# The last output tile of a 15-stage kernel in two halves, without the loads behind the end, and the gate's read-out ahead of the rotation

## The edit

Three things are changed. (1) In stage 14 the tiles m = 0 to 6 stay as they are, and m = 7 is made by a new function, `last_in_halves`: TensorE waits for all three weight tiles, then makes columns 0 to 255 over all 22 blocks into bank 3, signals, and makes columns 256 to 511 into bank 4. These are 132 matmuls of 256 columns. Ahead of it TensorE waits for `read_out` 200. VectorE reads each half out in an operation of its own, and SyncE stores each half in a DMA of its own. (2) SyncE no longer loads the three tiles beyond the 289, and ScalarE no longer converts them (`ahead=1`). (3) In stage 4, VectorE reads the gate out behind `head_var` and ahead of `head_newton` and the rotation of the same slot; it waits for the same counts as before.

```diff
-            for n in range(n_tiles // RING * RING, n_tiles + AHEAD):
+            for n in range(n_tiles // RING * RING, n_tiles):
                 sp.wait_ge(lo_landed[n % RING], 16 * (n // RING))
                 sp.dma_start(w_raw[:, n % RING, :], weights[n % N_TILES]).then_inc(landed[n % RING], 16)
-            for m in range(KC):
+            for m in range(KC - 1):
                 sp.wait_ge(read_out, READ0[LAST] + m + 1)
                 sp.dma_start(out[:, m:m + 1, :], X[:, m:m + 1, :]).then_inc(stored, 16)
-            sp.wait_ge(stored, 16 * KC)
+            for n in range(2):
+                at = slice(S // 2 * n, S // 2 * (n + 1))
+                sp.wait_ge(read_out, READ0[LAST] + KC + n)
+                sp.dma_start(out[:, KC - 1:KC, at], X[:, KC - 1:KC, at]).then_inc(stored, 16)
+            sp.wait_ge(stored, 16 * (KC + 1))
...
-            adds_to_x(3, None, None, squared=False)
+            adds_to_x(3, None, None, squared=False, ahead=1)
...
+                    if j == GATE_TILE:
+                        dve.wait_ge(read_out, k.at(read_out))
+                        dve.wait_ge(tile_done, k.at(tile_done, 1))
+                        dve.tensor_tensor(at_SG[:, c % 2, :], ps[:, slot_bank(j), :], rx[:, :], ALU.mult).then_inc(read_out, 1)
                     if j - 1 in SUM_SLOT:
                         head_newton()
...
-                    if j == GATE_TILE:
-                        dve.wait_ge(read_out, k.at(read_out, -1))
-                        dve.wait_ge(tile_done, k.at(tile_done))
-                        dve.tensor_tensor(at_SG[:, c % 2, :], ps[:, slot_bank(j), :], rx[:, :], ALU.mult).then_inc(read_out, 1)
-                    elif j in V_TILES[1:]:
+                    if j in V_TILES[1:]:
...
-            adds_to_x(3, 0.5, None, None, None, squared=False)
+            adds_to_x(3, 0.5, None, None, None, squared=False, tiles=KC - 1)
+            for n in range(2):
+                at = slice(S // 2 * n, S // 2 * (n + 1))
+                dve.wait_ge(tile_done, sum(TILES) - 2 + n)
+                dve.scalar_tensor_tensor(X[:, KC - 1, at], ps[:, (KC - 1) % 4 + n, at], 0.5, X[:, KC - 1, at], ALU.mult,
+                                         ALU.add).then_inc(read_out, 1)
...
+            def last_in_halves(m):
+                slots = [(k.n["tile"] + n) % RING for n in range(3)]
+                k.up("tile", 3)
+                for u in slots:
+                    pe.wait_ge(lo_landed[u], k.up(lo_landed[u], 16))
+                for n in range(2):
+                    at = slice(S // 2 * n, S // 2 * (n + 1))
+                    for b in range(FF):
+                        u, w = slots[b // KC], slice(b % KC * P, b % KC * P + P)
+                        wh, wl = w_hi[:, u, w], w_lo[:, u, w].bitcast(F32R)
+                        for q, (a, x) in enumerate(((wh, mid_hi), (wh, mid_lo), (wl, mid_hi))):
+                            mm = pe.matmul(ps[:, m % 4 + n, at], a, x[:, b, at], start=b == 0 and q == 0,
+                                           stop=b == FF - 1 and q == 2)
+                    mm.then_inc(tile_done, 1)
...
-            down(READ0[14], bank_of(TILES0[14] - 2))
+            down(READ0[14], bank_of(TILES0[14] - 2), halves=True)
+            pe.wait_ge(read_out, READ0[15] - 4)
+            last_in_halves(KC - 1)
```

More of the change, by code:

```diff
@@ L68 @@
 TILES0 = [sum(TILES[:n]) for n in range(15)]
-READ0 = [4 + sum(READS[:n]) for n in range(15)]
+READ0 = [4 + sum(READS[:n]) for n in range(16)]
 LAST = 14
@@ L1227, in ple, with adds_to_x @@
                 split_x(KC - 1, 1, hi, lo, gain, order)
-            def adds_to_x(parts, scale, hi, lo, gain, squared=True, between=None, moved=()):
+            def adds_to_x(parts, scale, hi, lo, gain, squared=True, between=None, moved=(), tiles=KC):
                 if squared:
@@ L1240, in aside @@
                         between(u)
-                for u in range(KC):
+                for u in range(tiles):
                     bank = bank_of(k.n["prep"] - AHEAD) if parts == 1 else u % 4
@@ L1891, in ple, with down @@
                 k.up(split_lo, KC)
-            def down(first, last_pair):
-                for m in range(KC):
+            def last_in_halves(m):
[12 more added lines that the diff above has]
+                    mm.then_inc(tile_done, 1)
+            def down(first, last_pair, halves=False):
+                for m in range(KC - halves):
                     pe.wait_ge(read_out, max(first if m // 2 % 2 == last_pair // 2 else first - 1, k.at(read_out, -3)))
```

## What the kernel has to compute

```python
# dilated attention: the gate is the last 512 columns of the input projection
u = h @ w_in
q, k, v, gate = jnp.split(u, [QKV_DIM, 2 * QKV_DIM, 3 * QKV_DIM], axis=-1)
...
y = o.reshape(B, S, ATTN_OUT_DIM) * jax.nn.silu(gate)
return y @ w_out

# second feed-forward, the last thing that is computed; w_down is 2816 x 1024
x = x + 0.5 * swiglu_ffn(x, ffn2_norm[l], ffn2_w_gate[l], ffn2_w_up[l], ffn2_w_down[l])
```

## Where the time went without the edit

| | us |
|---|---|
| median of 3 runs | 1806.8 (1805.18 to 1809.13) |
| profiled execution, as timed | 1804.61 |
| its span, first to last instruction | 1802.6 |
| TensorE busy | 1786.7 (99%) |
| VectorE busy | 899.9 (50%) |
| ScalarE busy | 1132.3 (63%) |
| GpSimd busy | 314.5 (17%) |
| granted TensorE clock, mean | 0.999 of 2.4 GHz |

### Profiler output for the unedited kernel

How to read it: one execution, slowest core, us unless ns; L and a number is a source line. 1 busy time by engine, 2 the same in 40 slices (tenths; PEclk the granted TensorE clock), 3 DMA queues, 4 the chain that set the end, 5 groups by cost and what they waited for, 6 DMA issues and landing times.

```text
span 1802.6 us, 24380 instructions
## 1 busy us (share of the span) xinstructions
PE 1786.7 (99%) x8989; PEld 1417.9 (79%) x8989; DVE 899.9 (50%) x1588; ACT 1132.3 (63%) x1548; POOL 314.5 (17%) x409
## 2 busy tenths in 40 slices
PE   8999999999999999999999999999999999999999
PEld 6887677777777888888888876767777888888887
DVE  6999667756757673222211166696754432222100
ACT  6677768666666776665544475666575666666443
POOL 1222011332322111111111110100101111111110
PEclk9999999999999999999999999999999999999999
DMA  8899688676565787888889966545657888888897
GB/s 250 192 212 198 173 229 198 161 169 148 146 150 130 187 192 188 194 193 180 200 217 230 226 165 149 122 115 136 150 123 185 194 194 196 196 190 193 202 217 189
DMA packets 94040, 328.06 MB, mean 182 GB/s; under 512 B 12416, under 2 KB 12544, under 8 KB 93184
## 3 DMA queue, kind: packets, MB, share of 16 engines
q0 software_dynamic: 47440, 158.36, 47.2%
q1 hardware_dynamic: 43920, 157.57, 27.3%
q10 hardware_dynamic: 2592, 10.94, 1.7%
HBM read 162.45 MB, written 6.29 MB: 94 GB/s over the span
## 4 chain that ended last, share of the span: by engine, by line
PE 82%; DVE 12%; ACT 3%; DMA 1%; issue 1%; ACTq 0%; DVEq 0%; SPq 0%
PE ps L1793 69%; DVE cv_acc L1333 4%; PE ps L1810 3%; DVE tmp L1333 3%; PE ps L1868 2%; PE ps L2073 1%; PE ps L2085 1%; PE ps L2331 1%; DMA w_lo<-w_raw 1%; PE ps L2292 1%; PE ps L2114 1%; PE ps L2376 1%; PE ps L2389 1%; PE ps L2041 1%; PE ps L2236 0%
## 5 line engine op out<-in xcount | busy, mean ns | idle before, releaser
L1793 PE MATMUL ps<-H_hi,w_hi 128*128 128x512 f32 x1256 | 501.6, 399 | 3.4 <-DMA w_lo<-w_raw 3.4
L1793 PE MATMUL ps<-H_hi,w_lo 128*128 128x512 f32 x1256 | 489.2, 389 | 0.0
L1793 PE MATMUL ps<-H_lo,w_hi 128*128 128x512 f32 x1256 | 489.0, 389 | 0.0
L490 POOL DMA_DIRECT2D w_lo<-w_raw x289 | 249.3, 863 | 1362.2 <-ACT w_lo L569 1327.8
L555 ACT ACTIVATE w_hi<-w_raw 128x1024 fp32r<-128x1024 f32 x292 | 306.9, 1051 | 123.6 <-PE ps L1793 110.0
L569 ACT ACTIVATE w_lo<-w_raw 128x1024 fp32r<-128x1024 f32 x292 | 305.1, 1045 | 0.0
L1793 PEld LDWEIGHTS ps<-H_hi,w_hi 128*128 128x128 f32 x1256 | 235.8, 188 | 60.6 <-issue 10.3
L1793 PEld LDWEIGHTS ps<-H_lo,w_hi 128*128 128x128 f32 x1256 | 235.9, 188 | 54.2 <-issue 6.5
L1793 PEld LDWEIGHTS ps<-H_hi,w_lo 128*128 128x128 f32 x1256 | 235.8, 188 | 49.9
L1186 DVE SCALAR_TENSOR_TENSOR X<-ps,X 128x512 f32<-128x512 f32 (+1 forms) x36 | 27.0, 750 | 237.0 <-PE ps L1793 229.4
L1793 PE MATMUL ps<-mid_lo,w_hi 128*128 128x512 f32 x352 | 136.9, 389 | 0.0
(11 more groups left out here) (378 smaller groups left out, 2725.9 us busy)
## 6 DMA issues: line engine op xcount, KB each, us to landing
w_raw<-weights SPq DMA_DIRECT2D x292, 512.0 KB, 4.6
w_lo<-w_raw POOLq DMA_DIRECT2D x289, 512.0 KB, 5.4
cv_yl<-cv_a POOLq DMA_DIRECT2D x8, 256.0 KB, 3.4
pl_P<-spill ACTq DMA_DIRECT2D x1, 2048.0 KB, 10.1
spill<-X ACTq DMA_DIRECT2D x8, 256.0 KB, 5.5
X<-spill ACTq DMA_DIRECT2D x2, 1024.0 KB, 5.4
out<-X SPq DMA_DIRECT2D x8, 256.0 KB, 6.6
at_C<-cv_Y POOLq DMA_DIRECT2D x7, 256.0 KB, 7.8
```

The source lines that it names most:

```text
L490: pool.dma_start(w_lo[:, u, :], w_raw[:, u, :], accum_op=ALU.add).then_inc(lo_landed[u], 16)
L1793: mm = pe.matmul(ps[:, bank, :], w, x, start=first and n == 0 and q == 0, stop=last and n == len(blocks) - 1 and q == 2, skip_group_check= ...
```

## Measured

Change in run time: +0.28%.

The changed kernel takes 1810.8 us (median of 11 runs, 1807.7 to 1816.2) where the kernel before takes 1805.2 (11 runs, 1803.9 to 1810.7): a ratio of 1.0028 with an interval of 1.0017 to 1.0039, that is 3.1 to 7.0 us slower. The forecast was +4.3 us, on a median of 1806.8.

A forecast was written before the change was run, and what follows sets the result against it. TensorE, with 82% of the chain and no pause through the last projection, was taken to bound the kernel. Terms -0.5 + 3.3 + 0.45 - 0.27 - 0.3 + 1.65 = +4.3 us on 1806.8 gave 1811.1 us, range 1807.0 to 1814.5.

The forecast's parts named there:

- The wait (+3.3): Before m = 7, TensorE stands until the last weight tile's low half lands: +3.3 us, bounds +2.9 and +6.3.
- The upper bound of 7.7: Last low half's DMA takes 7.7 us, as before the change, landing at 1790.4, if dropping the loads does not shorten it.
- The last tile (+0.45): In m = 7, 132 matmuls of 256 columns replace 66 of 512: 15.4 us, +0.45, bounds -0.3 and +0.9.
- the middle taken between 113 and 120 ns: Last tile's 256-column step put at 116.7 ns, between overhead going with the columns (113) and per matmul (120).
- The tail (-0.27 and -0.3): Behind the last matmul, the halved read-out saves 0.27 us on VectorE and the halved store 0.3 us.
- The gate (-0.5): Attention stage, first chunk: earlier gate read-out brings the scores forward, -0.5 us, bounds 0 and -0.6; other three chunks nothing.
- The cover of 0.6 us: Chunks 1 to 3: 0.6 us of VectorE's idle time is left after hiding the later Newton and variance steps.
- the rival that it would not: Moved gate read-out delays the rotation before the scores 1 us in each of chunks 1 to 3: +3, 1814 us; 7%.
- The clock (+1.65): In or soon behind the pause before m = 7, the granted clock falls to half for 3.4 us: +1.65 us.
- forecast (+4.3): Whole kernel: all terms including the clock fall sum to +4.3 us, median 1811.1 us; 50%.
- rival (+2.7): The clock holds behind the pause: the sum without the clock term, +2.7 us, 1809.5 us; 32%.
- The high end of the range: Slowest time in the range: the forecast with a low-half landing near 7.7 us, given as 1814.5 us.

The follow-up runs named there:

- e5: Changed kernel with SyncE's three idle loads behind the end kept; 1814.6 us against 1805.0 for the kernel before.
- e1: Kernel before, with only the wait for all three weight tiles added ahead of m = 7's first matmul; 1813.0 us against 1804.7 before.
- e2: Changed kernel, but the first half waits for each weight tile where its first block is reached; 1804.1 us against 1804.7 for the kernel before.
- e8: Changed kernel with waits spread to each tile's first block and the last tile cut into 384 and 128 columns; one execution, 1807.1 us.
- a3: Changed kernel executed again unchanged, for the clock behind the pause; one execution, 1807.9 us.
- e6: Changed kernel with a longer pause: m = 6 is stored a second time and TensorE waits for it; 1812.5 us against 1805.0 before.
- e7: Changed kernel with each weight tile waited for at its block and only m = 7's last three blocks cut in two; 1803.6 us against 1805.2 before.

## Afterwards

### Why the prediction came out as it did

**The wait (+3.3) was right in mechanism and place.** It measured +3.08, with a landing of 4.4 us instead of 4.7 and TensorE back 4.5 us after the issue. The upper bound of 7.7 is what e5 and e1 show with the loads kept (7.6 and 7.8), so what the landing hung on was read rightly from the queue of SyncE. With the waits spread (e2) 0.2 us of the end section's loss are left, so this term, with the clock behind it, is the loss.

**The last tile (+0.45) was mis-sized.** The step that failed is the middle taken between 113 and 120 ns. The halves run at 120.0 ns, the upper bound, and the tile costs 132 x 0.120 - 14.96 = +0.88 in TensorE's starts and +0.80 at VectorE, since the last matmul is shorter. The 13.3 ns are paid per matmul at this clock. e8 would have been the rows to take it from; before, nothing spoke for either. By the Trainium skill (TensorE: Matmul & The Clock Gate, Back-to-back issue gap) a matmul by itself takes 2.5 ns over its columns at full clock, so the 66 additional ones would cost an estimated 0.17 us. The trace does not agree: its rows show 13.3 ns each in this stream, and the measurement decides.

**The tail (-0.27 and -0.3) was right:** the read-out is 0.42 us as forecast, the store landed in 1.7, and together they gave -0.51. The bytes saved 0.24 (0.51 - 0.27), where the rows before gave 0 to 0.34. By the Trainium skill (DMA: Bandwidth & Descriptors, Anatomy of one DMA) the bytes of a DMA on GpSimd's path move at 436 GB/s, and 128 KB less would save an estimated 0.30. This store is on SyncE's queue; it landed in 1.7 us instead of 2.0, a difference that agrees.

**The gate (-0.5) was right in size**, with -0.46 at the scores, -0.43 at the end and the read-outs where they were forecast: 348.47 - 2.46 = 346.0 and 422.80 - 2.03 = 420.8. In the second chunk the variance step's successor on ScalarE starts at 429.07 - 2.03 = 427.0 (forecast 427.1), and the next Newton step at 429.0, where it was. The cover of 0.6 us held, and the rival that it would not has no support. What failed is the step that put the whole gain into the wait before the scores: it went from 0.71 to 0.50, not to 0.2, and the rest was won ahead of it.

**The clock (+1.65) is the step that failed as a yes or no.** The prediction counted on a fall because the pause would be longer than the 2.75 us behind the last matmul; the pauses of 2.85 us in the first profile and a3 had none. It falls in three of five executions. So forecast (+4.3) and rival (+2.7) were not two theories of one kernel but two outcomes of it, at +2.9 and +4.4. Its price was 1.47 instead of 1.65: of a 256-column step, 120 ns at full clock and 213.5 at half (e6: 23 steps from 1791.25 to 1796.16), the 13.3 ns are not there at the low clock, so 3.4 us hold 16 steps and lose 16 x 0.0935 = 1.5.

**The sum.** The own terms are +2.94, and +3.8 with three falls in five. The five profiled executions give +4 and the 11 timed runs +5.5 (3.1 to 7.0), which holds both. If more is behind the 5.5, it lies upstream: the mean granted clock of the 11 runs was 0.9975, against 0.9989 in 27 runs of before and 0.9985 in 15 others. A fall of 3.4 us at half is 0.0009 of the span; three in five make 0.0006 of the 0.0010 to 0.0014 between them. e2 has the same code upstream and 0.9991, so the code there is not the cause. Nor do the five profiles show a delay there: m = 6 is read out at 1782.6 to 1786.5 in them, 1784.6 in the mean, and at 1784.5 before. Whether more falls upstream in the 11 runs were chance was not settled. At the same mean clock of 0.998 the kernels stand at 1809.3 and 1805.8 (means of 4 and 3 runs), which is near the own terms again.

**Luck.** The forecast time, 1811.1, lies 0.3 us from the measured 1810.8 because two errors cancel. The 1806.8 that it starts from was the median of three runs, 1.6 above that of the 11, and the measured difference is 1.2 above the forecast one. The +4.3 itself is near the +4.4 of an execution with a fall partly because the tile, 0.35 too cheap in the sum, stands against the wait and the clock, each 0.2 too dear. The high end of the range was said to be the forecast with a landing near 7.7; that is 1811.1 + 3.0 = 1814.1 and not 1814.5, which changes nothing here.

### What to carry to other kernels

Before a loop is cut so that its parts run through all inputs again, look at where the last input becomes ready: put each wait at the block that needs it, in the first part, and cut only the last blocks, as in e7. A DMA that nobody waits for may still set a queue's order; once somebody waits beside it, that order has a price (3.2 us here, and nothing without the wait). Where a pause of TensorE is borderline for the clock, forecast two outcomes with their shares, and profile the changed kernel more than once.

### What the runs showed that I had not expected

- A step of a matmul with its own weights is 13.3 ns over its columns at 256, 384 and 512 columns at full clock, has a floor of 0.11 us at 128, and is its columns alone at half clock (213.5 ns for 256).
- Equal pauses of 2.83 to 2.85 us did and did not bring the clock down. It then stayed at half for 3.4 us; behind pauses of 5.6 to 6.3 us it was 6.8 us in all three cases.
- The span of one profiled pair differed by 2.46 us ahead of the first edit, nearly as much as the change's own 2.94. Distances between two rows of one execution, as from the gate tile to the scores, repeat to 0.02 us from profile to profile and show a gain of 0.46 us that no median can.
